# Transformer block on eight cores: tiles turned by transposing DMAs in place of identity products, in the per-token stage

**Profiler page.** The page is one execution under the profiler, slowest core; times in us unless marked ns, Lnnn a source line. Parts: engine busy times, 40 slices in busy tenths (PEclk is TensorE's granted clock), DMA queues, the critical chain, the costliest instruction groups (busy, mean ns, idle before and its releaser), DMA issues.

```text
span 2384.2 us, 37547 instructions; the slowest of 8 cores (2350.7 to 2384.2 us)
## 1 busy us (share of the span) xinstructions
PE 2131.1 (89%) x12806; PEld 1070.2 (45%) x13040; DVE 1032.8 (43%) x1470; ACT 893.9 (37%) x1424; POOL 678.3 (28%) x681
## 2 busy tenths in 40 slices
PE   3788787688879869999999999999999999999796
PEld 1344444355545534444444444444444444444343
DVE  3567777355764624315315314323423423423423
ACT  3466886143445452304304314313313313322312
POOL 3352334653574233004104104203203202302103
PEclk9999999899999979999999999999999999999898
DMA  6637898588677556533742743643553553553250
GB/s 176 194 115 194 195 211 172 130 160 162 132 154 159 132 181 236 177 146 133 234 159 110 237 166 124 208 183 140 182 207 141 160 212 127 169 187 141 97 168 36
DMA packets 90441, 390.20 MB, mean 164 GB/s; under 512 B 9488, under 2 KB 36112, under 8 KB 61456
## 3 DMA queue, kind: packets, MB, share of 16 engines
q1 hardware_dynamic: 82000, 350.55, 44.0%
q0 software_dynamic: 8256, 37.23, 11.4%
HBM read 370.44 MB, written 67.11 MB: 184 GB/s over the span
## 4 chain that ended last, share of the span: by engine, by line
PE 75%; DMA 8%; issue 5%; DVE 4%; POOL 3%; ACT 3%; SPq 2%; DVEq 0%; ACTq 0%; POOLq 0%
PE bank L1117 19%; PE bank L1129 18%; PE bank L1143 5%; PE bank L1155 4%; PE bank L1079 4%; PE bank L1074 4%; PE bank L944 3%; PE bank L854 3%; PE bank L930 3%; DMA s_cs<-cs_keep 3%; PE bank L1087 2%; DMA y_keep<-s_yst 2%; DMA s_xb<-x 2%; PE bank L909 1%; PE bank L864 1%
## 5 line engine op out<-in xcount | busy, mean ns | idle before, releaser
L1117 PE MATMUL bank<-s_cT,s_slot 128*128 128x512 bf16 x2007 | 442.5, 380 | 2.3 <-issue 0.2
L1129 PE MATMUL bank<-s_slot,s_uT 128*128 128x512 bf16 x2001 | 440.9, 379 | 2.5
L1117 PEld LDWEIGHTS bank<-s_cT,s_slot 128*128 128x128 bf16 x2048 | 200.8, 98 | 242.7 <-issue 2.2
L1129 PEld LDWEIGHTS bank<-s_slot,s_uT 128*128 128x128 bf16 x2048 | 200.4, 98 | 241.6
L787 POOL TENSOR_SCALAR s_stat<-s_stat 128x1 f32<-128x1 f32 x96 | 26.9, 280 | 958.7 <-ACT s_junk L1337 955.4
L1629 DVE TENSOR_TENSOR s_uT<-s_sg 128x512 bf16<-128x512 f32 x256 | 177.3, 693 | 276.9 <-ACT s_sg L1373 276.9
L1337 ACT ACTIVATE s_junk<-s_hh 128x1024 bf16<-128x1024 f32 x96 | 101.3, 1056 | 485.5 <-DVE s_hh L1607 453.1
L1607 DVE TENSOR_TENSOR s_hh<-bank,s_hh 128x512 f32<-128x512 f32 x128 | 88.4, 690 | 435.6 <-PE bank L1129 384.0
L1373 ACT ACTIVATE s_sg<-bank 128x512 f32<-128x512 f32 x256 | 152.8, 597 | 299.5 <-PE bank L1117 297.8
L710 POOL TENSOR_TENSOR s_AB<-s_t 128x512 bf16<-128x512 f32 x96 | 169.3, 1784 | 165.0 <-DVE s_t L1514 125.7
L930 PE MATMUL bank<-s_aT,s_wdl 128*128 128x512 bf16 x723 | 183.6, 399 | 27.3 <-DVE s_t L1514 16.2
(11 more groups left out here) (108 smaller groups left out, 2707.6 us busy)
## 6 DMA issues: line engine op xcount, KB each, us to landing
s_slot<-wSb SPq DMA_DIRECT2D x192, 1024.0 KB, 6.0
wSb<-wS POOLq DMA_DIRECT2D x24, 1024.0 KB, 13.2
s_cs<-cs_keep SPq DMA_DIRECT2D x48, 512.0 KB, 5.6
s_xb<-x SPq DMA_DIRECT2D x32, 512.0 KB, 4.6
s_hh<-x SPq DMA_DIRECT2D x8, 2048.0 KB, 21.1
out<-s_hh SPq DMA_DIRECT2D x32, 512.0 KB, 9.9
s_bias<-rpbx SPq DMA_DIRECT2D x8, 1472.0 KB, 12.8
aT_keep<-s_aT SPq DMA_DIRECT2D x8, 1024.0 KB, 8.6
```

The lines of the kernel that those rows point to most:

```text
L1117: m = e.matmul(bk[:, :], lhsT=wu[:, fc % 4, kc, :], rhs=cT[:, kc, :], start=(kc == 0), stop=(kc == 7))
L1129: m = e.matmul(bks[tt][:, :], lhsT=uT[:, fc, tt * 128:(tt + 1) * 128], rhs=wd[:, k, :], start=(fc == 0), stop=(fc == 31))
```

**Starting point.**

- median of 3 runs: 2380.53 us (2374.22 to 2390.51)
- profiled execution: 2385.25 us
- its span, slowest core: 2384.2 us (eight cores: 2350.7 to 2384.2)
- mean granted TensorE clock, share of full: 0.966 on that core
- TensorE busy: 2131.1 us, 89%
- VectorE busy: 1032.8 us
- ScalarE busy: 893.9 us
- GpSimd busy: 678.3 us
- DMA: 390.20 MB, mean 164 GB/s

**Task.**

```python
mixed = (jax.nn.sigmoid(gate_na) * (y_na @ w_branch_na[i])
         + jax.nn.sigmoid(gate_dil) * (y_dil @ w_branch_dil[i]))
h = h + mixed @ w_out[i]
c = rms_norm(h, g_mlp[i])
h = h + jnp.square(jax.nn.relu(c @ w_up[i])) @ w_down[i]      # 1024 -> 4096 -> 1024
e = rms_norm(h, g_ple[i])
h = h + jax.nn.sigmoid(e @ w_ple_gate[i]) * (p[i] @ w_ple_proj[i])   # p: 4096 x 256 per sequence
...
return rms_norm(h, g_final)
```

**Modification.** Each `cn` tile is turned by one transposing DMA, SBUF to SBUF, that ScalarE issues where its copy stood; the identity products and the copies are gone. p comes to the kernel as 256 x 4096, so that its tile is loaded turned, into one of two buffers. `cn` has three buffers in place of two, and the ring of PSUM banks has eight in place of seven. A `cn` buffer is free when its DMA has landed, where before it was free after the products.

```diff
-    p_d = din("p", [SEQ, 256], F32)
+    p_d = din("p", [256, SEQ], F32)
...
-        pT = sb(es, "pT", [128, 2, 512], BF16)
-        pb = sb(es, "pb", [128, 4, 256], BF16)
-        cn = [sb(es, f"cn{i}", [128, D], BF16) for i in range(2)]
+        pT = [sb(es, f"pT{i}", [128, 2, 512], BF16) for i in range(2)]
+        cn = [sb(es, f"cn{i}", [128, D], BF16) for i in range(3)]
...
-        ps = Ring("ps", 7, at)
-        psT = Ring("psT", 1, at)
-        cnr = Ring("cn", 2, at)
+        ps = Ring("ps", 8, at)
+        cnr = Ring("cn", 3, at)
...
             def load_p(g):
-                w.wait_ge("ptr", g - 1)
-                e.dma_start(out=pb[:], in_=p_d[g * 512:(g + 1) * 512, :].rearrange("(t p) n -> p t n", p=128)).then_inc(
-                    pb_in.up(("pb", g), by=16), 16)
+                w.wait_ge("pp_end", g - 2)
+                e.dma_start(out=pT[g % 2][:], in_=p_d[:, g * 512:(g + 1) * 512].rearrange("(k p) s -> p k s", p=128)).then_inc(
+                    pT_in[g % 2].up(("pT", g), by=16), 16)
...
             def first_bank(*value):
                 i = ps.take(w, *value)
-                if ps.n <= 7:
+                if ps.n <= 8:
...
-            def transposes(key, kind, g, tt):
-                psT.take(w, key, g, tt)
-                w.wait_ge("free", "pj", *pj.last[1])
-                w.wait_ge("cn", kind, g, tt)
-                src = cn[cnr.held(kind, g, tt)]
-                for c in range(8):
-                    m = e.transpose(out=ptr_b[:, c * 128:(c + 1) * 128], in_=src[:, c * 128:(c + 1) * 128], identity=identb[:])
-                m.then_inc(pe_done.up((key, g, tt), ("free", "cn", kind, g, tt)), 1)
...
                 for c in range(8):
                     gate(g, c)
                     branches(g, c)
-                    if 2 <= c <= 5:
-                        transposes("ctr", "c", g - 1, c - 2)
-                    if c == 6:
-                        p_transposes(g - 1)
...
-            def evac(key, kind, g, tt):
-                w.wait_ge(key, g, tt)
+            def turn(kind, g, tt):
+                i = cnr.held(kind, g, tt)
+                w.wait_ge("cn", kind, g, tt)
                 if kind == "c":
                     w.wait_ge("ple_end", g - 1)
                 else:
                     w.wait_ge("up_end", g)
-                e.copy(out=cT[:, :, tt * 128:(tt + 1) * 128], in_=ptr_b.rearrange("p (c j) -> p c j", c=8)).then_inc(
-                    act_done.up(("cT", kind, g, tt), ("free", "psT", key, g, tt)), 1)
...
+                e.dma_start(out=cT[:, :, tt * 128:(tt + 1) * 128], in_=cn[i][:], transpose=True).then_inc(
+                    cT_in[i].up(("cT", kind, g, tt), ("free", "cn", kind, g, tt), by=16), 16)
...
                     if g > 0 and 2 <= c <= 5:
-                        evac("ctr", "c", g - 1, c - 2)
-                    if g > 0 and c == 6:
-                        p_evac(g - 1)
+                        turn("c", g - 1, c - 2)
...
                 for tt in range(4):
                     if g > 0:
-                        evac("etr", "e", g - 1, tt)
+                        turn("e", g - 1, tt)
                     square("c", 0, g, tt, ("h1", g, tt))
...
-        m["p"] = np.ascontiguousarray(p[b])
+        m["p"] = np.ascontiguousarray(p[b].T)
```

More of the change, by code:

```diff
@@ L282, in build_program @@
         banks = [es.enter_context(nc.psum_tensor(f"bank{i}", [128, 512], F32)) for i in range(8)]
-        ptr_b = banks[7][:, :].bitcast(BF16)
         identb = sb(es, "identb", [128, 128], BF16)
@@ L386, in build_program @@
         yg_in = sem("yg_in")
-        pb_in = sem("pb_in")
+        pT_in = [sem(f"pT_in{i}") for i in range(2)]
+        cT_in = [sem(f"cT_in{i}") for i in range(3)]
         h_in = [sem(f"h_in{i}") for i in range(2)]
@@ L1144, in wout @@
                         m.then_inc(pe_done.up(("wo", g, tt, hf), ("slot_read", l), ("wo_end", g)), 1)
-                    if g > 0:
-                        transposes("etr", "e", g - 1, tt)
             def ple(g):
@@ L1160, in ple @@
                         for kc in range(2):
-                            m = e.matmul(bk[:, :], lhsT=pT[:, kc, tt * 128:(tt + 1) * 128], rhs=wPP[:, kc, hf * 512:(hf + 1) * 512],
+                            m = e.matmul(bk[:, :], lhsT=pT[g % 2][:, kc, tt * 128:(tt + 1) * 128], rhs=wPP[:, kc, hf * 512:(hf + 1) * 512],
                                          start=(kc == 0), stop=(kc == 1))
@@ L1169, in pe_program @@
                     gates(g + 1)
[L1170 to L1173, removed]
                 up(g)
@@ L1177, in pe_program @@
                     wout(g + 1)
-                else:
-                    for tt in range(4):
-                        transposes("etr", "e", g, tt)
                 ple(g)
@@ L1398, in act_program @@
                     for tt in range(4):
-                        evac("ctr", "c", g, tt)
-                    p_evac(g)
+                        turn("c", g, tt)
                 relu(g)
@@ L1407, in act_program @@
                     for tt in range(4):
-                        evac("etr", "e", g, tt)
+                        turn("e", g, tt)
                 ple(g)
```

**Outcome.** Run time went down by 1.4%.

The changed kernel takes 2348.63 us (median of 4) against 2380.62 us (median of 4): ratio 0.9856, 95% interval 0.9828 to 0.9884.
The profile after, from its page: busy time of each engine, and the DMA queues (packets, MB, share of 16 engines).

The account below looks back on a forecast made before the run. The prediction took TensorE to set the end in the per-token stage; 28 us of removed products plus 4 us in the last group gave 32 us, so 2348 us. It predicted 2350 us, range 2338 to 2420.

Parts of the forecast that it names:

- The sum of the removed products: First seven groups of the per-token stage: 63 groups of eight identity products leave TensorE's path, 0.44 us each, 28 us saved.
- 4 us for its two turns: Last group, nothing hides its turns: 2 to 3 us saved at the first, about as much at the second.
- 10.8 us of slack: Gate loop: last turned tile can be issued at sigmoid's end, 1505.59, and is wanted at 1516.42.
- a landing estimated well below 6 us: Transposing DMA of 256 KB alone, judged from a 1 MB slot that lands in 6.0 us.
- The way to slower: Seven groups, both turns: DMAs costing some 15 us miss slack by 5 us or more; 70 less 32, about 2420 us.
- the slower outcome: Whole kernel slower by over 1%, chance 0.25; against faster by over 1% 0.55, within 1% 0.2.

**Why the prediction was right.**

**The cause.** The kernel became faster because TensorE, which is busy nearly without a break in the per-token stage (1144.05 of the 1150 us from 1050 to 2200), no longer runs the identity products. With the products put back beside the DMAs, 63 groups of eight that nobody reads, the kernel took 2374.23 us in place of 2347.30. The traces show it more sharply: from the first `up` product to the end, mean of eight cores, the kernel before took 1419.0 us, the changed one 1386.5, and the changed one with products 1412.8. So the products are 26.3 of the 32.5 us saved there. The last group's shorter pauses (5.6 us on the slowest core) give most of the rest.

**The sum of the removed products.** The forecast took 0.44 us for each group of eight, from the difference of two passes of the gate loop (5.19 and 4.75 us), not from the durations listed for the products (some 0.22 us each, overlapping), and multiplied by the 63 groups that stand between other products: 28 us. After, all passes take 4.75 us; with products put back 5.20. The 58 groups behind the first `up` product cost 26.3 us, 0.45 us each. Right.

**The last group.** The forecast was 4 us for its two turns, which nothing hides. Its first pause shrank from 21.9 to 19.2 us, its second turn and the end after it by 2.9 us: 5.6 us. Right in kind, a little low. The DMA chain still costs some 7 us of the 19.2 us pause: from the first issue (2192.05) to the first `up` product (2200.27) are 8.2 us, of which 1.28 us are the fourth tile's own normalisation.

**What was added stays beside the path.** The forecast compared 10.8 us of slack, from the last turn of a gate loop to the products that want it, with a landing estimated well below 6 us. The slack measured 10.47 us; landing took 3.0 to 10.7 us, median 4.0, on the slowest core, so the estimate held for the median and not for the maximum. It was enough: the longest landing (issued at 1084.62) belongs to a tile that the gated embedding first uses at 1099.14, 14.5 us later, and on all eight cores TensorE waits for a turn in the last group only. The way to slower, a cost of about 15 us for each DMA, did not occur: 1.25 us to issue and 4.0 us to land, by the medians.

**What was luck.** The forecast had no trace of a transposing DMA, so that it would land in time was a guess, and it gave 0.25 to the slower outcome. And 2348 us hits the measured time more closely than the forecast deserves: executions of the changed kernel took 2342.72 to 2349.96 us. For the stretch from the first `up` product on, its terms give 58 x 0.44 + 4 = 29.5 us, and the traces 32.5 us.

**How near the edge it is.** The forecast set its slack against a typical landing, and the margin looks wider than it is. With each tile turned twice the kernel took 2375.43 us, 28.1 us more and most of the gain, though that doubling was expected to cost 6.5 us. Single issues of that kernel took up to 8.40 us, landings up to 17.8 us, and ScalarE stood still for 13.02 us with its sigmoids undone. So the change is free at this load of the DMA engines, not free in general.

**Other parts of the change.** With seven banks in place of eight, the kernel took 2338.86 and 2356.41 us, and 1387.0 us from the first `up` product to the end (1386.5 with eight); no trace, of before or after, shows TensorE waiting for a bank of the ring from 1050 us on. With ScalarE's copies put back beside the DMAs, the ratio to the kernel before was 0.9871 (0.9828 to 0.9914) and that stretch took 1386.8 us. So neither the bank nor the 69.5 us that ScalarE no longer works carried the gain. That p comes turned counts through its eight groups of products; its load and the added buffers were not run alone. With the products put back they are all in place, and that kernel is 6.2 us shorter than the one before, of which the last group explains 5.6; so little is left for them.

**Beside the Trainium skill.** The Trainium skill, "VectorE: DVE Perf Modes", section "The three transpose paths", gives 390 ns on TensorE and 1309 ns by DMA for a 128 x 128 bf16 tile. By that alone the change would look like a loss. In this trace eight of them cost TensorE 0.44 us in a running stream, and the DMA of eight lands in 4.0 us; the DMA is slower, but it is not what sets the end. The Trainium skill, "Advanced Engine Details and Errata", section "X-Bar Transpose (TRN2)", calls transposing DMAs as fast as regular ones. The trace does not agree here; by the DMA summary of the changed kernel from 1000 to 2349 us (packets, MB, share of 16 engines):

```profile
q1 hardware_dynamic: 33803, 217.55, 46.0%
q10 hardware_dynamic: 63360, 15.74, 7.5%
```

Plain transfers move 217.55 MB in 46.0% of 1349 us, 351 GB/s while they hold the engines; the transposing ones 15.74 MB in 7.5%, 156 GB/s. Their packets are also far smaller, 248 bytes on average against 6.4 KB; which of the two makes them slower, no run shows.

**What to carry to other kernels.**

Price work on the bounding engine by the difference between two passes of the same loop, one with it and one without, and count only the instances that stand between other work; the few exposed ones are priced from their own chain. Work moved to a DMA is free only if it lands within the slack at its worst, not at its median, so look at the longest landing and the longest issue under the other transfers. A DMA issued from a compute engine's queue also holds that engine's next instructions, though not the one that already runs: ask what is behind it.

**What the runs showed of the hardware.**

- A transposing DMA of a 128 x 1024 bf16 tile from SBUF to SBUF took 1.25 us to issue from ScalarE (median) and 3.0 to 10.7 us to land (median 4.0), in 1056 packets, on the slowest core of the changed kernel.
- The issue is not of fixed length: 3.2 us at most on that core, 5.8 us on another, 8.40 us with twice as many transposes. The issuing engine begins nothing new meanwhile (issue at 1264.36 for 8.40 us, next instruction at 1272.98), but an instruction that has begun runs on (a copy at 2194.34 for 1.01 us, the next issue at 2194.41).
- While it holds the DMA engines, a transposing DMA moves 156 GB/s, in packets of 248 bytes, against 351 GB/s of the plain ones beside it, in packets of 6.4 KB.
- Eight identity products of 128 columns, each listed with 0.22 us, cost TensorE 0.44 to 0.45 us in a running stream.
- After a wait of 6.67 us TensorE's granted clock was 0.50 (1.2 GHz) from 1274 to 1278 us: eight products of 512 columns took 3.57 us in place of 1.89.
